# Causal mask of a tile's own keys: from mask products on TensorE to an addition on VectorE and a select on GpSimd

## What was changed

The mask products go. For the maxima, VectorE adds `maskq` to the own scores and writes the sum to `mix`, then takes its maximum; both stand behind the maxima of the history. For the weights, GpSimd sets the weights of later keys to zero, after the exponential, and `weigh` waits for that before the product of the own keys.

```diff
+            own_probs = lambda h, T: (pT[0:T, 8, 0:T], pown[0:T, 0:T])[h % 2]
...
+                def own_masked(n, h):
+                    T = T_OF(n)
+                    pool.wait_ge(sem("pT_exp"), KEYS_BEFORE(n) + (HB(n) + 1) * (h + 1))
+                    pool.affine_select(out=own_probs(h, T), in_=own_probs(h, T), pattern=[[1, T]], compare_op=ALU.is_ge, fill=0.0,
+                                       base=0, channel_multiplier=-1).then_inc(sem("own_masked"), 1)
...
                     power(vr[0:T, :], var[0:T, :], 64, "v_var", n, "v_rstd")
+                    own_masked(n, 0)
+                    own_masked(n, 1)
                     if n < NT:
                         power(rstd[:, :], ssum[:, :], DM, "x_sq", n + 1, "rstd")
+                    own_masked(n, 2)
                     power(yr[0:T, :], ysum[0:T, :], SI, "y_sq", n, "y_rstd")
+                    own_masked(n, 3)
...
                     for h in range(FH):
-                        pe.matmul(bank[2][0:T, h * P:h * P + T], qT[0:AUG, h, 0:T], kc[0:AUG, h, 0:T], start=True, stop=False)
-                        mm = pe.matmul(bank[2][0:T, h * P:h * P + T], ident[0:T, 0:T], maskq[0:T, 0:T], start=False, stop=True)
+                        mm = pe.matmul(bank[2][0:T, h * P:h * P + T], qT[0:AUG, h, 0:T], kc[0:AUG, h, 0:T], start=True, stop=True)
                     mm.then_inc(sem("own_scores"), 1)
...
-                                pe.matmul(bank[bk][0:T, 0:T], kc[0:AUG, h, 0:T], qT[0:AUG, h, 0:T], start=True, stop=False)
-                                mm = pe.matmul(bank[bk][0:T, 0:T], maskq[0:T, 0:T], ident[0:T, 0:T], start=False, stop=True)
+                                mm = pe.matmul(bank[bk][0:T, 0:T], kc[0:AUG, h, 0:T], qT[0:AUG, h, 0:T], start=True, stop=True)
...
+                        pe.wait_ge(sem("own_masked"), n * FH + h + 1)
                         pe.matmul(bank[2][0:T, h * 65:h * 65 + 65], own[0:T, 0:T], vt[0:T, h, :], start=(HT == 0), stop=True).then_inc(sem("pv"), 1)
...
-                    dve.wait_ge(sem("own_scores"), n + 1)
-                    then(dve.tensor_reduce(mh[0:T, :, 0], bank[2][0:T, :].rearrange("p (h n) -> p h n", h=FH)[:, :, 0:T], X, ALU.max))
                     for h in range(FH):
                         for c in range(HB(n)):
...
                             dve.tensor_reduce(mh[0:T, h, c + 1:c + 2], bank[6 + i % 2][0:T, 0:w], X, ALU.max).then_inc(sem("hist_max"), 1)
+                    dve.wait_ge(sem("own_scores"), n + 1)
+                    prev(dve, sem("xmid_stored"), n * 16)
+                    own4 = mix[0:T, 0:512].rearrange("p (h n) -> p h n", h=FH)[:, :, 0:T]
+                    then(dve.tensor_tensor(own4, bank[2][0:T, :].rearrange("p (h n) -> p h n", h=FH)[:, :, 0:T], bc(maskq[0:T, 0:T].rearrange("p (h n) -> p h n", h=1), [T, FH, T]), ALU.add))
+                    then(dve.tensor_reduce(mh[0:T, :, 0], own4, X, ALU.max))
```

More of the change, by code:

```diff
@@ L613, in tile @@
                             else:
-                                ins = act.activation((pT[0:T, 8, 0:T], pown[0:T, 0:T])[h % 2], bank[bk][0:T, 0:T], ACT.Exp)
+                                ins = act.activation(own_probs(h, T), bank[bk][0:T, 0:T], ACT.Exp)
                             ins.then_inc(sem("pT_exp"), 1)
```

## The program it belongs to

```python
def fox_block(q, k, v, Fq, Fk, qpos, kpos):
    s = jnp.einsum('bqhd,bkhd->bhqk', q, k).astype(jnp.float32) * (FOX_HEAD_DIM ** -0.5)
    s = s + (jnp.moveaxis(Fq, 1, 2)[..., :, None] - jnp.moveaxis(Fk, 1, 2)[..., None, :])
    s = jnp.where(kpos[None, :] <= qpos[:, None], s, -jnp.inf)
    p = jax.nn.softmax(s, axis=-1)
    return jnp.einsum('bhqk,bkhd->bqhd', p.astype(v.dtype), v)
```

## The kernel as it stood

| what | value |
|---|---|
| time, median of 3 runs | 3655.9 us (3655.28 to 3656.31) |
| the profiled execution: its time, its span | 3655.63 us, 3653.9 us |
| PE busy | 3047.0 us (83%) |
| DVE busy | 2164.6 us (59%) |
| POOL busy | 1442.7 us (39%) |
| ACT busy | 1057.2 us (29%) |
| PE busy, 320 to 720 us (five windows of 80 us) | 76.26, 77.85, 78.03, 76.50, 77.14 us |
| chain that ended last | DMA 45%; PE 9%; DVE 8% |

### Its profile

The page is one execution under the profiler, slowest core; times in us unless marked ns, Lnnn a source line. Parts: engine busy times, 40 slices in busy tenths (PEclk is TensorE's granted clock), DMA queues, the critical chain, the costliest instruction groups (busy, mean ns, idle before and its releaser), DMA issues.

```text
span 3653.9 us, 29380 instructions
## 1 busy us (share of the span) xinstructions
PE 3047.0 (83%) x9023; PEld 1414.5 (39%) x9023; DVE 2164.6 (59%) x5159; ACT 1057.2 (29%) x3284; POOL 1442.7 (39%) x1185
## 2 busy tenths in 40 slices
PE   6999999997769977887897798788778878887777
PEld 4566666665213323332333333233233323332222
DVE  1334443335975875685577568657755865785444
ACT  1212222224232233222323322332232233223222
POOL 0000000002445554554554454545545554554553
PEclk6799999998979999999999999999999999999999
DMA  8410000034999999999999999999999999999998
GB/s 323 149 36 22 24 21 21 21 124 175 416 377 421 421 422 418 421 420 418 416 420 410 422 419 413 419 411 421 420 407 422 421 417 412 421 420 419 421 418 350
DMA packets 196495, 1219.15 MB, mean 334 GB/s; under 512 B 35696, under 2 KB 36656, under 8 KB 55792
## 3 DMA queue, kind: packets, MB, share of 16 engines
q0 software_dynamic: 156672, 1140.92, 75.5%
q1 hardware_dynamic: 39664, 76.34, 5.8%
HBM read 1205.68 MB, written 11.50 MB: 333 GB/s over the span
## 4 chain that ended last, share of the span: by engine, by line
DMA 45%; PE 9%; DVE 8%; issue 7%; ACT 5%; POOL 4%; POOLq 0%
DMA shared<-in_uv,eidx_even 23%; DMA shared<-in_uv,eidx_odd 21%; PE bank L991 8%; DVE shared L1293 5%; POOL shared L956 4%; ACT wt L1091 2%; ACT dg L1095 2%; ACT ge L1088 1%; PE bank L1003 0%; DVE ti L1176 0%; DVE shared L1211 0%; DVE shared L1208 0%; DVE shared L1178 0%; ACT L1063 0%; ACT L1061 0%
## 5 line engine op out<-in xcount | busy, mean ns | idle before, releaser
L991 PE MATMUL bank<-shared,dg 128*128 128x512 f32 (+1 forms) x4352 | 2004.8, 623 | 527.2 <-ACT dg L1095 527.2
L991 PEld LDWEIGHTS bank<-shared,dg 128*128 128x128 f32 (+1 forms) x4352 | 770.4, 191 | 1754.0 <-ACT dg L1095 951.2
L956 POOL DMA_INDIRECT shared<-in_uv,eidx_even x576 | 733.3, 1273 | 778.8 <-PE bank L991 649.7
L1293 DVE CUSTOM_DVE_ANT_0 shared<-shared,h_even 128x1024 f32<-128x1024 f32 x576 | 702.0, 1222 | 501.9 <-DMA shared<-in_uv,eidx_even 501.0
L956 POOL DMA_INDIRECT shared<-in_uv,eidx_odd x512 | 662.3, 1294 | 629.7 <-PE bank L991 541.1
L1293 DVE CUSTOM_DVE_ANT_0 shared<-shared,h_odd 128x1024 f32<-128x1024 f32 x512 | 625.3, 1222 | 422.6 <-DMA shared<-in_uv,eidx_odd 421.6
L1088 ACT ACTIVATE ge<-dots 128x2 f32<-128x2 f32 x544 | 110.6, 203 | 1879.1 <-DVE dots L1293 1879.0
L1095 ACT ACTIVATE dg<-ident,wt 128x128 f32<-128x128 f32 x1024 | 355.2, 394 | 16.7
L978 PE MATMUL bank<-wk,h2T 128*128 128x512 f32 x512 | 260.5, 595 | 0.0
L388 PE MATMUL bank<-shared,hT 128*128 128x512 f32 (+3 forms) x576 | 219.7, 541 | 0.0
L294 POOL TENSOR_SCALAR qr<-qs 128x8 f32<-128x8 f32 (+1 forms) x9 | 1.8, 197 | 413.4 <-DVE qs L741 413.4
(11 more groups left out here) (291 smaller groups left out, 2038.6 us busy)
## 6 DMA issues: line engine op xcount, KB each, us to landing
wout<-in_w_ada SPq DMA_DIRECT2D x10, 2048.0 KB, 10.9
shared<-in_w_in SPq DMA_DIRECT2D x1, 10288.0 KB, 34.7
shared<-in_uv,eidx_even POOLq DMA_INDIRECT x576, 12.5
shared<-in_uv,eidx_odd POOLq DMA_INDIRECT x512, 12.5
kh<-in_w_ada SPq DMA_DIRECT2D x2, 2048.0 KB, 13.5
wout<-in_w_out SPq DMA_DIRECT2D x1, 4096.0 KB, 13.1
xn<-in_x_prompt SPq DMA_DIRECT2D x8, 512.0 KB, 5.3
xt<-in_x_prompt SPq DMA_DIRECT2D x8, 512.0 KB, 4.5
```

The lines of the kernel that those rows point to most:

```text
L956: pool.indirect_dma_start(ring[:, k % RING, :], None, a["uv"], bass.IndirectOffsetOnAxis(flat(eidxs[n % 2][:, :, :])[:, k:k + 1], 0)).then ...
L991: mm = pe.matmul(bank[SUM_BANK(n) + c][at:at + T, :], dg[:, k % RING, 0:T], ring[:, k % RING, DM + 512 * c:DM + 512 * c + 512], start=(k = ...
L1293: ins = dve.tensor_tensor_reduce(ring[:, sl, 0:DM], ring[:, sl, 0:DM], h2s[n % 2][:, :], 1.0, 0.0, ALU.mult, ALU.add, dots[:, k:k + 1])
```

## A guess before measuring

TensorE, nearly always busy in the block of nine tiles, was taken to bound it. Four tiles at 0.75 us (3.0), three at 1.55 (4.6), tiles 0 and 1 about 0.5: 8.1 us, giving 3647.8 us, range 3644.5 to 3653.0.

## Measured

The kernel needs nearly the same time, 0.26% less.

The changed kernel takes 3647.09 us (median of 9 runs, 3639.28 to 3650.16) against 3655.33 us for the kernel before (9 runs, 3653.88 to 3657.09). The ratio is 0.9974, 95% interval 0.9964 to 0.9985: faster by 8.2 us. The runs of the changed kernel lie 10.9 us apart, those of the kernel before 3.2 us. The profiled execution took 3649.04 us (before 3655.63 us), its span is 3647.3 us (before 3653.9 us).

What follows compares the result with a forecast made beforehand.

Steps and rivals of the forecast that it cites:

- a mask product costs TensorE 0.23 us: TensorE, nine tiles: each mask product takes 0.23 us, eight per tile, but not all of it comes off the end.
- the own maximum moved behind brings the history scores forward by 0.72 us: VectorE's maxima: 0.72 us on the own maximum moves behind, so history scores and all following on TensorE come 0.72 us earlier.
- the negated maximum comes about 0.75 us later and stays hidden by about 1 us: End of VectorE's maxima: from 383.96 to about 384.7, wanted by TensorE at about 385.7; less hidden with two pieces per head.
- tiles 6 to 8 gain about 1.55 us each: TensorE without gaps by key there: four mask products, 0.9 us, come off less a small wait; three tiles at 1.55 us.
- The wait for the first exponentials: By key in tiles 6 to 8: a small wait, no size given, taken off the 0.9 us of four mask products.
- GpSimd's select is hidden but for tile 1: Weights by key: the select has at least a head's work of TensorE in front of its reader, except in tile 1.
- in tiles 2 to 5 the end waits for vn: Weights by key: vn hangs on ScalarE's squares, which hardly move, so 0.05 us there; four tiles at 0.75 us in all.
- 0.5 us of gain for tiles 0 and 1 together: First two tiles of the block: about 0.5 us together in the sum of gains.
- the strongest way to the other side: VectorE's longer path, y chain behind, ends last in nine tiles, 0.75 us more each: 3662.7 us; slower by over 0.2%: 0.04.

## Review

### Why the time came out as forecast, and which steps did not

The kernel got 8.2 us faster, 3655.33 to 3647.09 us; the forecast was 3647.8 us in a range of 3644.5 to 3653.0 us. The main cause is that the tiles whose pace TensorE sets got shorter in two places. First, VectorE takes the maxima of the history before its own, and the history scores that wait for them start 0.73 us earlier. Second, in the weights by key a mask product of 0.23 us per head is gone, worth 0.17 us in tile 3 and 0.64 to 0.85 us in tiles 4 to 8. Together tiles 3 to 8 take 0.81, 1.35, 1.40, 1.40, 1.40 and 1.56 us less, 7.9 us in all. With the products by key put back (overwritten, so that only their time counts) these tiles still gained 0.64 to 0.73 us, which separates the halves. With VectorE's order put back, tile 8, the one tile of them whose clock stayed at full, lost 1.46 us of its 1.56. That is not the whole balance: of the two profiled executions the one after is 6.6 us shorter, and in it tile 0 gave another 3.9 us, tiles 1 and 2 took back 7.1 us, the set-up 1.65 us, and 3.5 us came off behind the tiles, where no code changed.

Point by point:

- That a mask product costs TensorE 0.23 us, and that not all eight per tile come off the end: so it was. Of 1.8 us a tile at full clock, 0.81 to 1.56 us came off in tiles 3 to 8.
- That the own maximum moved behind brings the history scores forward by 0.72 us: they wait less and come 0.73 us earlier in tile 3, and 0.72 to 0.73 us earlier in the other tiles from 2 to 8.
- That the negated maximum comes about 0.75 us later and stays hidden by about 1 us: in tile 3 it came 0.60 us later and was ready 1.16 us ahead of its reader, in tiles 4 to 8 by 0.89 to 1.03 us.
- That tiles 6 to 8 gain about 1.55 us each: measured 1.40, 1.40 and 1.56 us. The wait for the first exponentials, 0.24 us in tile 6, was a little larger than allowed for.
- That GpSimd's select is hidden but for tile 1: nearly so. TensorE waited for it in 4 of 36 cases, 1.5 us in all, three of them in tile 1 and one of 0.20 us in tile 2.
- The step that failed first: that in tiles 2 to 5 the end waits for vn, a result of VectorE that the last products of the weights read, and that the mask products by key therefore bring only 0.05 us there. That was read in tile 3 alone, where TensorE waited 0.25 us for it, and carried over to its neighbours. It held in tile 3 (0.81 us in all). In tiles 4 and 5 the work on a longer history hides vn, and they gained 1.35 and 1.40 us, not 0.75. The trace of before showed it: in tile 4 vn is ready at 469.44 us, and the product that reads it starts at 469.97 us with no wait in front.

```profile
469.02 0.42 DVE L827 TENSOR_TENSOR vn<-um,vr 128x256 f32<-128x256 f32 x1
469.75 0.39 PE L484 MATMUL bank<-vt,pown 128*128 128x65 f32 x2
469.97 1.06 PE L494 MATMUL bank<-vn,wsT 128*128 128x64 f32 x8
```

- The term that failed by most: 0.5 us of gain for tiles 0 and 1 together, and nothing of TensorE's clock anywhere. Tile 0 gained 3.90 us. There the granted clock was at half from 143.7 to 153.9 us and from 160.7 to 181.2 us already before, and a mask product of 64 by 64 took 0.40 us (next start minus its own):

```profile
146.06 0.47 PE L434 MATMUL bank<-maskq,ident 64*64 64x64 f32 x2
146.46 0.47 PE L433 MATMUL bank<-kc,qT 97*64 97x64 f32 x2
```

The own scores of that tile alone went from 3.19 us (145.69 to 148.88) to 0.88 us, also at half clock. The four score products in a row take 0.22 us each; in turn with mask products they took 0.41:

```profile
147.34 1.08 PE L446 MATMUL bank<-kc,qT 97*64 97x64 f32 x8 [0.56 <-ACT qT L609]
148.22 5.59 PE L457 MATMUL bank<-kh,qT 97*64 97x512 f32 x8
```

The weights by key gave the rest, 1.61 us.

- Tiles 1 and 2 lost 3.54 and 3.52 us in the profiled execution, since TensorE's clock fell to half four times in them instead of once. In tile 1 TensorE idled 1.64 us behind the own scores instead of 0.75, waiting for VectorE, and the drop followed. With the mask products of these two tiles put back as mere filling (overwritten) they lost 0.53 and 0.72 us only, and the kernel took 3642.88 us. With only those by key put back, in every tile, tile 1 lost 3.31 us again. So the total is right partly by luck, because errors met. In the profiled execution, against the forecast's terms, tiles 1 and 2 lost about 7.8 us and the set-up 1.65 us; tile 0 gained 3.4 us more, tiles 4 and 5 1.25 us more, and the stretch behind the tiles gave 3.5 us that no term had.
- That the strongest way to the other side is VectorE's longer path ending last in every tile, at 3662.7 us: it did not come, as the maximum stayed hidden. With VectorE's own maxima in front the kernel did end on the other side, at 3681.7 us, but through TensorE's waits and its clock.

The Trainium skill, in TensorE: Matmul & The Clock Gate, section Part 1: The HAM clock gate, says of the array's clock that "the default state is throttled, and activity releases the throttle", with 1.2 and 2.4 GHz as the two levels. The traces agree: every stretch is at 0.50 or at 1.00 of the full clock, and the drop right behind the own scores of tile 1 is absent from the two profiles in which mask products stand among these scores and present in the three in which they do not. In its section HAM oscillation the same page tells of a loop in which the wait of every iteration throttles the array anew. The run with VectorE's order put back shows that pattern, one drop or more in each of tiles 2 to 7, which lost 27.7 us together against the kernel before. The waits are shorter here: the page's loop waits some 3 to 5 us for a DMA, and in tile 3 of this run TensorE idled 2.25 us for VectorE.

Three things stay open. PEER, whose code is unchanged, was 2.6 us shorter from the first gather on in the profiled execution after than in the one before. It was shorter in the other three kernels too, by 3.8 us with tiles 1 and 2 filled, 2.5 us with the products by key put back and 0.5 us with VectorE's order put back. The clock alone does not account for it: it was at half there for 131 us before, 102 us after, and 103 us in the last of these kernels, which gained the least.

The runs of the changed kernel lie 10.9 us apart, while those of before lie 3.2 us apart. Drops of the clock that come and go from run to run would fit in part: the fastest run, 3639.28 us, has the highest mean granted clock, 0.972. But the next, 3639.91 us, has 0.968, and so has the one of 3649.04 us. With the filling in tiles 1 and 2 the runs still lay 8.5 us apart.

And the order of the maxima was not tried alone, with the mask products left on TensorE. In tile 3 of the kernel before, TensorE starts the history scores at 380.31 us, behind the mask products, and VectorE is held until 380.85 us by other work. By these rows most of the 0.73 us should not need the mask moved; no run here shows it.

### What to carry to other kernels

Where one engine takes maxima of several products in program order, put first those that another engine waits for, and the one that nobody waits for behind: here that was worth 1.46 us with the same work, in the one tile whose clock stayed at full in both orders. Before taking small products off TensorE, look whether they stand in front of a wait: in tile 1 those of the maxima cost nothing, and with the mask products gone the clock fell there and in tile 2, which lost 7.1 us together. And read the gating wait in each size of tile before multiplying a gain by the number of tiles.

### What the runs showed of the hardware

In these traces the clock fell without a long pause of TensorE in front: one drop followed an idle time of 1.64 us (with 0.78 us idle shortly before), another one of 2.25 us, and products behind that one took about twice as long (16 small ones 3.51 us, against 1.90). An idle time of 0.80 us in the same place of tile 3 brought none, nor did 1.88 us in tile 8 of the kernel with VectorE's order put back, where longer history products follow.

GpSimd's select (of 128x128 in 32 of 36 cases, else of 64x64) took 0.29 to 0.30 us in the median, at most 0.83 us, and products of TensorE waited for it 4 times in 36:

```profile
L303 POOL TENSOR_SCALAR_AFFINE_SELECT pT<-pT x18: 233/294/834, 159.4 to 790.8; 128x128 f32<-128x128 f32 x16, 64x64 f32<-64x64 f32 x2
L303 POOL TENSOR_SCALAR_AFFINE_SELECT pown<-pown x18: 232/298/791, 162.0 to 794.4; 128x128 f32<-128x128 f32 x16, 64x64 f32<-64x64 f32 x2
  PE bank L496: 1.5, 4
  PEld bank L496: 0.8, 3
```

The first two rows give the count and the shortest, median and longest time in ns. The last two give the waits that ended with it, in us and times, for products and for weight loads.
